# The table of powers moved from VectorE to GpSimd, one recurrence tile computed earlier, and the last norm worked in pairs of tiles

## What was changed

Opening: VectorE stops after the first power and signals GpSimd, which computes all further powers and the input factors (the same 38 or so instructions on the same tiles) ahead of its coefficient tiles. VectorE goes on with the first four doublings and half of the fifth, and waits for the table only ahead of `s5_f1(0)`. `s5_uu(0)` and `s5_f1(1)` move ahead of the modulation columns.

Last norm: instructions on VectorE take two tiles of the half at once (512 elements a partition), the gain is applied by ScalarE as the scale of its shift instruction. In the second half all eight tiles are summed ahead of the mean, with the sign turned, ScalarE squares the mean, TensorE forms the centred tiles 4 to 7 in PSUM by an identity product plus the mean, and VectorE finishes tiles 6 and 7 itself.

```diff
@@ -430,6 +431,14 @@
 
             return PS[:, 4 * (p % 2) + 2 * h + i // 2, (i % 2) * H2:(i % 2) * H2 + H2]
 
+        def twice(a):
+            return a.rearrange("p (o n) -> p o n", o=1).broadcast_to([P, 2, H2])
+        def centred(i):
+            return PS[:, 4 * (N_PAIRS % 2) + 2 + i, :].rearrange("p (m n) -> p m n", m=2)
         HID = {"A": 0, "CV": 22, "B": 30, "C": 52, "D": 84}
 
 
@@ -496,7 +505,10 @@
             sp.wait_ge(nm_l, normed_done(8, 7, 0))
             sp.dma_start(out[:, :, half(0)], X[:, :, half(0)]).then_inc(out_done, 16)
             for k in range(0, KT, 2):
-                sp.wait_ge(nm_l, normed_done(8, k + 1, 1))
+                if k < 6:
+                    sp.wait_ge(nm_l, normed_done(8, k + 1, 1))
+                else:
+                    sp.wait_ge(nm_y, 2)
                 sp.dma_start(out[:, k:k + 2, half(1)], X[:, k:k + 2, half(1)]).then_inc(out_done, 16)
             sp.wait_ge(out_done, 16 * 5)
 
@@ -1108,7 +1120,17 @@
                         last.then_inc(acc_ready, 1)
             last_product(P_HGRNO + 1, 7, KT)
             sq_relu(P_FFN_D, 7, "D")
-            norm_sums(8, 1)
+            b, c = norm_bank(8, 1), half(1)
+            pe.wait_ge(nm_xs, 2 * LN_INDEX[8] + 2)
+            mm(PS[:, b + 1, c], ones_d, nv[:, 0, c], start=True, stop=True).then_inc(nm_mean, 1)
+            pe.wait_ge(nm_sa, square_adds_done(8, 6, 1))
+            mm(PS[:, b, c], ones_d, SQA[:, c], start=True, stop=False)
+            pe.wait_ge(nm_sq, squares_done(8, 7, 1))
+            mm(PS[:, b, c], ones_d, sq[:, 1, c], start=False, stop=True).then_inc(nm_mm, 1)
+            pe.wait_ge(free_dve, N_PAIRS - 1)
+            for i in range(2):
+                mm(centred(i), ones_d, twice(nv[:, 0, c]), start=True, stop=False)
+                mm(centred(i), ident, X[:, 4 + 2 * i:6 + 2 * i, c], start=False, stop=True).then_inc(nm_ctr, 1)
 
 
         @block.scalar
@@ -1170,10 +1192,14 @@
                         nc.scalar.copy(class_half(Hh[:, k, :], h), X[:, k, c].rearrange("p (n r) -> p n r", r=4)).then_inc(nm_h, 1)
                         continue
                     t = tmp[:, k % 4, c]
-                    if n < 8:
-                        A(Hh[:, k, c], t, ACT.Identity, bias=shift(k)).then_inc(nm_h, 1)
+                    if n == 8:
+                        if h and k >= 4:
+                            t = centred(0)[:, k - 4, :]
+                        A(X[:, k, c], t, ACT.Identity, bias=shift(k), scale=LNP[:, 6, k:k + 1]).then_inc(nm_l, 1)
+                        continue
+                    A(Hh[:, k, c], t, ACT.Identity, bias=shift(k)).then_inc(nm_h, 1)
                     if n in LN_INDEX:
-                        A(X[:, k, c], t, ACT.Identity, bias=shift(k)).then_inc(nm_xb if n < 8 else nm_l, 1)
+                        A(X[:, k, c], t, ACT.Identity, bias=shift(k)).then_inc(nm_xb, 1)
 
             def norm(n, shift=None):
 
@@ -1195,10 +1221,13 @@
                     split_half(P_ATTN + 1, 1)
                 else:
                     normed(n, 0, (6, 7), shift)
+                    if n == 8:
+                        act.wait_ge(nm_mean, 2 * LN_INDEX[8] + 2)
+                        A(mu[:, half(1)], PS[:, norm_bank(8, 1) + 1, half(1)], ACT.Square).then_inc(nm_m2, 1)
                     rsqrt_estimate(n, 1)
                 if n in SECOND:
                     split_half(SECOND[n], 0)
-                normed(n, 1, range(KT), shift)
+                normed(n, 1, range(KT - 2 if n == 8 else KT), shift)
                 if n in LN_INDEX and n < 8:
                     act.wait_ge(nm_xb, 16 * (LN_INDEX[n] + 1))
 
@@ -1682,48 +1711,7 @@
             step(TT(ar[:, 1, :], pr[3], cos, ALU.mult))
             link(TT(ai[:, 1, :], pr[3], sin, ALU.mult))
-
-            part = etmp[:, :, :, :, :].rearrange("p c l i h -> p (c l i h)").rearrange("p (x j i) -> p x j i", x=4, i=32)
...
-            step(TS(pr[16], ar[:, 1, :], -1.0, None, ALU.add))
-            square(1)
...
-            products4(ar[:, 1:8, :], ai[:, 1:8, :], rep(QP[:, 0, 0, :], 7), rep(QP[:, 1, 0, :], 7), 7)
-            sums2(QP[:, 0, 1:8, :], QP[:, 1, 1:8, :], 7)
-            dve.sem_inc(s5_s["tab"], 1)
+            TS(pr[16], ar[:, 1, :], -1.0, None, ALU.add).then_inc(s5_s["rot1"], 1)
...
@@ -1739,10 +1727,11 @@
                 step(TT(CS[:, 0, lo:hi, n:2 * n], p0[:, 1], p1[:, 0], ALU.subtract))
                 link(TT(CS[:, 1, lo:hi, n:2 * n], p0[:, 0], p1[:, 1], ALU.add))
 
+            for k in range(4):
+                double(k, 0, 32)
             dve.wait_ge(nm_mm, 8)
             TS(PS[:, 7, :], PS[:, 7, :], RMS_EPS, None, ALU.add).then_inc(nm_v, 1)
-            for k in range(4):
-                double(k, 0, 32)
+            double(4, 0, 16)
             dve.wait_ge(nm_r0, 1)
             link(STT(yv[:, :], yv[:, :], -0.5, PS[:, 7, :], ALU.mult, ALU.mult))
             STT(Rn[:, :], yv[:, :], 1.5, PS[:, 5, :], ALU.add, ALU.mult).then_inc(s5_s["rn"], 1)
@@ -1820,11 +1809,15 @@
                 TT(Gl[:, t, :], PS[:, 7, :], Gh[:, t, :].bitcast(F32), ALU.subtract).then_inc(s5_s["gl"], 1)
 
             dve.wait_ge(bc_in, 16)
+            dve.wait_ge(s5_s["tab"], 1)
             s5_f1(0)
-            double(4, 0, 32)
+            double(4, 16, 32)
+            double(5, 0, 16)
             dve.wait_ge(s5_s["ru"], 1)
-            step(V_.tensor_copy(PS[:, 0, 448:], PS[:, 5, 0:NC_S5]))
-            double(5, 0, 16)
+            link(V_.tensor_copy(PS[:, 0, 448:], PS[:, 5, 0:NC_S5]))
+            dve.wait_ge(xu_in, 16)
+            s5_uu(0)
+            s5_f1(1)
 
             dve.wait_ge(consts_in, 16 * 6)
             dve.wait_ge(s5_s["col"], 1)
@@ -1835,8 +1828,6 @@
             step(V_.tensor_copy(AB_f[:, :, :].rearrange("p a t -> p (a t)"), PS[:, 4, 32:48]))
             TT(ABg[:, :, :], PS[:, 4, 32:48].rearrange("p (o x) -> p o x", o=1).broadcast_to([P, 8, 16]),
                GS[:, P:].rearrange("p (g o) -> p g o", o=1).broadcast_to([P, 8, 16]), ALU.mult).then_inc(s5_s["ab"], 1)
-            dve.wait_ge(xu_in, 16)
-            s5_uu(0)
             dve.wait_ge(s5_s["sel"], 1)
             V_.tensor_copy(AB_U[:, :, :].rearrange("p g a -> p (g a)"), PS[:, 5, P:2 * P]).then_inc(s5_s["abu"], 1)
             sync()
@@ -1848,7 +1839,6 @@
             s5_uu(1)
             dve.wait_ge(rho_done, 1)
             s5_states(0)
-            s5_f1(1)
             for t in range(KT):
                 if t < KT - 1:
                     s5_kf(t)
@@ -1949,8 +1939,12 @@
                     link(STT(nv[:, 0, c], mu[:, c], -1.0, mu[:, c], ALU.mult, ALU.mult))
                     dve.wait_ge(nm_mm, 8 + halves_done(n, h))
                     STT(nv[:, 2, c], PS[:, b, c], eps, nv[:, 0, c], ALU.add, ALU.add).then_inc(nm_v, 1)
-                    for k in range(AHEAD):
-                        step(TT(tmp[:, k % 4, c], X[:, k, c], mu[:, c], ALU.subtract))
+                    if n == 8:
+                        for k in (0, 2):
+                            step(TT(tmp[:, k:k + 2, c], X[:, k:k + 2, c], twice(mu[:, c]), ALU.subtract))
+                    else:
+                        for k in range(AHEAD):
+                            step(TT(tmp[:, k % 4, c], X[:, k, c], mu[:, c], ALU.subtract))
                 else:
                     dve.wait_ge(nm_mm, 8 + halves_done(n, h))
                     TS(nv[:, 2, c], PS[:, b, c], eps, None, ALU.add).then_inc(nm_v, 1)
@@ -1968,8 +1962,6 @@
                 t = tmp[:, k % 4, c]
                 if n in LN_INDEX:
                     if k >= AHEAD:
-                        if n == 8 and k >= 4:
-                            dve.wait_ge(nm_l, normed_done(8, k - 4, h))
                         link(TT(t, X[:, k, c], mu[:, c], ALU.subtract))
                     STT(t, t, gain(k), Rn[:, c], ALU.mult, ALU.mult).then_inc(nm_t, 1)
                 elif bias is None:
@@ -1977,9 +1969,38 @@
                 else:
                     STT(t, X[:, k, c], gain(k), Rn[:, c], ALU.mult, ALU.mult).then_inc(nm_t, 1)
 
+            def last_pair(k):
+                c = half(0)
+                t = tmp[:, k % 4:k % 4 + 2, c]
+                if k >= 4:
+                    dve.wait_ge(nm_l, normed_done(8, k - 3, 0))
+                    link(TT(t, X[:, k:k + 2, c], twice(mu[:, c]), ALU.subtract))
+                TT(t, t, twice(Rn[:, c]), ALU.mult).then_inc(nm_t, 2)
+            def last_half():
+                b, c = norm_bank(8, 1), half(1)
+                dve.wait_ge(nm_mm, 8 + halves_done(8, 1))
+                dve.wait_ge(nm_m2, 1)
+                STT(nv[:, 2, c], PS[:, b, c], LN_EPS, mu[:, c], ALU.add, ALU.subtract).then_inc(nm_v, 1)
+                for k in (0, 2):
+                    step(TT(tmp[:, k:k + 2, c], X[:, k:k + 2, c], twice(PS[:, b + 1, c]), ALU.add))
+                dve.wait_ge(nm_r0, 1 + halves_done(8, 1))
+                newton(Rn[:, c], nv[:, 2, c], mu[:, c], nv[:, 1, c])
+                for k in (0, 2):
```

(66 more changed lines are left out.)

## The computation

```python
def s5_mixer(h, a_re, a_im, log_step, b_re, b_im, c_re, c_im, d, w_out):
    lr = jnp.minimum(a_re, -1e-4); li = a_im; dt = jnp.exp(log_step)[:, None]
    mag = jnp.exp(lr * dt)
    abr, abi = mag * jnp.cos(li * dt), mag * jnp.sin(li * dt)
    den = lr * lr + li * li
    qr = ((abr - 1.0) * lr + abi * li) / den
    qi = (abi * lr - (abr - 1.0) * li) / den
    bbar = (qr + i qi) * (b_re + i b_im)                # complex
    x_t = (abr + i abi) * x_(t-1) + bbar @ u_t          # along the tokens, 64 groups of 64 states
    y = gelu(Re(c @ x) + d * h)
    val, gate = jnp.split(y @ w_out, 2, axis=-1)
    return val * jax.nn.sigmoid(gate)

def layer_norm(x, g, b):
    mu = jnp.mean(x, axis=-1, keepdims=True)
    var = jnp.mean(jnp.square(x - mu), axis=-1, keepdims=True)
    return (x - mu) * lax.rsqrt(var + LN_EPS) * g + b

# first_block:  layers S5 + swiglu, short convolution + swiglu, rms_norm
# second_block: layers attention + squared-relu MLP, HGRN2 + squared-relu MLP; the very last line:
x = layer_norm(DEEPNORM_ALPHA * x + y, ln_ffn_g[i], ln_ffn_b[i])
```

## Baseline

| | before |
|---|---|
| median of three runs | 2675.83 us (2673.01 to 2679.43) |
| profiled execution | 2675.05 us, span 2673.3 us |
| PE busy | 2624.0 us, 98% of the span |
| DVE busy | 1473.9 us, 55% |
| ACT busy | 1050.8 us, 39% |
| POOL busy | 105.1 us, 4% |
| mean granted TensorE clock | 0.993 |

### Profiler output for the unedited kernel

One profiled execution on the slowest core, in us unless ns is written; L12 is line 12 of the kernel. 1 busy time (PEld: TensorE's weight loads), 2 busy tenths in 40 slices (PEclk: granted clock), 3 DMA queues, 4 the chain that ended last, 5 costly groups with the idle time before them and its releaser, 6 DMA issues.

```text
span 2673.3 us, 38084 instructions
## 1 busy us (share of the span) xinstructions
PE 2624.0 (98%) x15914; PEld 2217.3 (83%) x15914; DVE 1473.9 (55%) x2218; ACT 1050.8 (39%) x1496; POOL 105.1 (4%) x118
## 2 busy tenths in 40 slices
PE   6999999999999999999999999999999999999997
PEld 3689888888898888888888888988888988988887
DVE  8878555555463333365555555744336777833335
ACT  4535222233342222255555555523223665522223
POOL 5610000000000000000000000000000000000000
PEclk8999999999999999999999999999999999999998
DMA  6074555423322222222222222132222122232220
GB/s 244 2 285 166 199 195 198 186 71 95 110 95 95 95 97 104 99 71 72 77 78 72 73 81 81 56 126 95 95 95 79 57 86 95 79 111 95 95 95 32
DMA packets 46246, 282.89 MB, mean 106 GB/s; under 512 B 6129, under 2 KB 8561, under 8 KB 20098
## 3 DMA queue, kind: packets, MB, share of 16 engines
q1 hardware_dynamic: 40146, 238.02, 25.9%
q0 software_dynamic: 5936, 42.51, 4.3%
HBM read 278.41 MB, written 2.10 MB: 105 GB/s over the span
## 4 chain that ended last, share of the span: by engine, by line
PE 85%; DVE 9%; ACT 3%; DMA 2%; issue 1%; SPq 0%; POOL 0%; DVEq 0%; ACTq 0%
PE PS L653 17%; PE PS L655 17%; PE PS L654 17%; PE PS L788 4%; PE PS L790 4%; PE PS L789 4%; PE PS L877 2%; PE PS L625 1%; PE PS L817 1%; PE PS L818 1%; PE PS L819 1%; PE PS L746 1%; PE PS L745 1%; PE PS L744 1%; DMA adab<-adaw 1%
## 5 line engine op out<-in xcount | busy, mean ns | idle before, releaser
L653 PE MATMUL PS<-Hl,Wh 128*128 128x512 f32 x1256 | 489.0, 389 | 0.8 <-DVE Wl L1582 0.7
L654 PE MATMUL PS<-Hh,Wl 128*128 128x512 f32 x1256 | 488.7, 389 | 0.0
L655 PE MATMUL PS<-Hh,Wh 128*128 128x512 f32 x1256 | 488.6, 389 | 0.0
L1145 ACT CAST Wh<-raw 128x2048 fp32r<-128x2048 f32 (+2 forms) x156 | 281.3, 1848 | 402.9 <-PE PS L655 380.7
L1582 DVE TENSOR_TENSOR Wl<-raw,Wh 128x2048 fp32r<-128x2048 f32 (+2 forms) x160 | 347.1, 2209 | 68.1 <-ACT Wh L1145 67.7
L653 PE MATMUL PS<-Gl,Wh 128*128 128x512 f32 x880 | 342.5, 389 | 0.0
L654 PE MATMUL PS<-Gh,Wl 128*128 128x512 f32 x880 | 342.4, 389 | 0.0
L655 PE MATMUL PS<-Gh,Wh 128*128 128x512 f32 x880 | 342.3, 389 | 0.0
L653 PEld LDWEIGHTS PS<-Hl,Wh 128*128 128x128 f32 x1256 | 235.7, 188 | 50.3 <-DVE Wl L1582 1.4
L655 PEld LDWEIGHTS PS<-Hh,Wh 128*128 128x128 f32 x1256 | 235.7, 188 | 48.9
L654 PEld LDWEIGHTS PS<-Hh,Wl 128*128 128x128 f32 x1256 | 235.7, 188 | 48.9
(11 more groups left out here) (436 smaller groups left out, 4783.6 us busy)
## 6 DMA issues: line engine op xcount, KB each, us to landing
raw<-wstream SPq DMA_DIRECT2D x152, 1024.0 KB, 6.4
raw<-wstream SPq DMA_DIRECT2D x64, 768.0 KB, 4.5
adab<-adaw POOLq DMA_DIRECT2D x40, 1024.0 KB, 5.6
raw<-wstream SPq DMA_DIRECT2D x20, 512.0 KB, 3.7
raw<-adap SPq DMA_DIRECT2D x4, 1024.0 KB, 10.9
ada_land<-adap SPq DMA_DIRECT2D x4, 1024.0 KB, 19.0
X<-xT SPq DMA_DIRECT2D x1, 2048.0 KB, 8.3
XU<-xU SPq DMA_DIRECT2D x1, 1536.0 KB, 16.2
```

The source lines that it names most:

```text
L653: mm(o, Wh[:, s, c0:c0 + P], xl[:, k, :], start=k == 0, stop=False)
L654: mm(o, Wl[:, s, c0:c0 + P], xh[:, k, :], start=False, stop=False)
L655: last = mm(o, Wh[:, s, c0:c0 + P], xh[:, k, :], start=False, stop=k == kt - 1)
L1145: nc.scalar.copy(w_high(p, h, widths[h]), raw[:, h, 0:widths[h]]).then_inc(split_h, 1)
```

## Timing with the edit

About level: a run takes 0.18% less time than it did.

| | before | after |
|---|---|---|
| median | 2676.13 us (20 runs) | 2671.32 us (2669.67 to 2674.4, 20 runs) |
| ratio to before | | 0.9982, 95% interval 0.9976 to 0.9988 |
| span of the profiled execution | 2673.3 us | 2669.3 us |
| PE busy | 2624.0 us | 2625.1 us |
| DVE busy | 1473.9 us | 1467.4 us |

The kernel is 4.8 us faster (2676.13 - 2671.32), with an interval of about 3.2 to 6.4 us by the ratio; the profiled pair differs by 4.0 us. The two traces can be laid side by side at three places: where the FIR part of unit 0 starts, where the last dense matmul starts, and the end.

What follows compares the result with a forecast made beforehand. The prediction took TensorE (PE busy 98% of the span) to bound the kernel between its two ends, so only the opening and last norm could move the end: 2675.8 - 2.8 - 1.0 = 2672.0 us, range 2668.0 to 2677.0.

Steps and rivals of the forecast that it cites:

- the band of 0.2%: Whole kernel: a time within 0.2% of the kernel before, chance 0.64; faster by over 0.2% had 0.30, slower 0.06.
- the sum: Whole kernel: 2675.8 us less 2.8 for the opening and 1.0 for the last norm gives 2672.0 us.
- The opening, forecast at 2.8 us: Opening: the product with the states of unit 0 follows them directly, at about 52.4 instead of 55.23 us.
- The chain: Opening: with the tile computed early, the product follows the states directly; the TensorE-bound recurrent stage then carries the shift.
- The price of the powers on GpSimd: Opening: powers of about 2,940 elements in some 38 instructions take GpSimd 10 to 12 us; table at 25 to 27.
- The time to spare on VectorE: Opening, before 39.02 us: VectorE, idle 0.49 us there before, has roughly 2 us to spare even with the moved tile.
- The last norm, forecast at 1.0 us: Last norm: VectorE ends near 2669.3 despite about 1.3 us idle; with two stores ready together, about 1 us gained.
- The way to a slower kernel that I had named: Opening: large fixed cost of small GpSimd instructions, powers of 25 us, opening loses 7 us net, time 2682 us; slower 0.06.

## Looking back

### Why the prediction was right, and what in it was wrong

**The main cause.** The change moved the computation of one coefficient tile (the imaginary part for unit 1) from behind the states of unit 0 to a place ahead of the modulation columns, and with it TensorE's transposes of that tile. VectorE had no room there before (0.49 us of idle time); with the powers on GpSimd and the tile not yet moved it stood idle 3.79 us there. The input product of unit 0 moved along; it took 0.6 us, and right behind its old place VectorE had waited 0.55 us for TensorE, so by these rows its move freed nothing; it was not tried alone. TensorE's product with the states of unit 0 then started at 52.75 instead of 55.23 us and took 1.96 us instead of 3.46, and TensorE, busy 98% of the span, carried that to the end: the last dense matmul came 3.8 us earlier. With the opening alone changed, the kernel took 2670.99 us against 2676.67 (another 21 runs of the old kernel); with the last norm alone changed, 2676.33. The whole change measured 2671.32 us against 2676.13.

**The time.** I forecast 2672.0 us, 0.14% less, inside the band of 0.2%; it came to 2671.32, 0.18% less. That the sum came so near is in part luck: the opening was forecast too small by 1.2 us in the traces and the last norm too large by 0.8, and the two misses nearly cancel.

**The opening, forecast at 2.8 us, gave 4.0 us in the profiled pair.** The chain was right: behind the states no tile and no transposes any more, and a recurrent stage that carries the shift to the end. The earlier start of the product is the forecast 2.8 us, once the 0.35 us are set aside by which the landed weights came later in the profiled run after. What I left out is the clock, another 1.5 us. I took the product with its old length of 3.46 us as its cost; its 32 instructions take 1.91 to 1.97 us in every later unit. TensorE had stood idle 4.89 us ahead of the transposes, and the granted clock was 0.50 (1.2 GHz) from 55.0 to 58.0 us; in the changed kernel, with 1.49 us of idle time, it stayed at 1.00 (2.4 GHz). With nine matmuls that compute nothing put into that gap of the old kernel, the product took 1.96 us there too, so the idle time was the cause and not the operands. All eight profiled runs agree: 3.46 to 3.68 us behind 4.0 to 6.6 us of idle time, 1.96 us where the longest idle time just ahead was 1.5 us. The Trainium skill states in "TensorE: Matmul & The Clock Gate", Part 1, that the throttled state is the default and activity releases it. The traces agree, at 3.46 us behind idle time against 1.96 us behind the filler for the same instructions.

**The price of the powers on GpSimd was forecast at 10 to 12 us and measured 11.6.** The cost for each element, 2.1 ns from a row of 512 elements, and a small allowance for each instruction were enough: 32 elements took 0.23 to 0.25 us, 224 took 0.67. The count was off: they are 32 instructions and not some 38, so the allowance came to some 0.17 us each ((11.6 - 6.2) / 32, with 6.2 us for 2,944 elements).

**The time to spare on VectorE, forecast at 2 us, was not there.** VectorE reached the modulation columns at 39.82 us, when they had been ready for half a microsecond (the small matmuls ended at 39.24). The room was there: 3.79 us, as the run with the tile put back shows. The step that failed is what was put into it. I took the moved tile at 2.05 us, as it had been, and it took 3.65; and I left out the input product of unit 0, 0.60 us, which moved along. The tile's first two instructions read two operands from SBUF; with GpSimd idle they took 0.69 and 0.68 us, with GpSimd at work 1.26 and 1.75, each ending 0.55 us behind the GpSimd instruction that it ran beside. The Trainium skill ("GPSIMD Engine Reference", section 1, Specifications) states that GpSimd and VectorE share their SBUF interfaces, with contention where a VectorE instruction has two inputs in SBUF; the traces agree, at the numbers just given. It cost nothing here, because TensorE took up the selection (the matmuls that need VectorE's result) only at 40.96, behind its transposes, and VectorE had that result at 40.68. With the tile put back behind the states and GpSimd still computing the powers, the same contention was on the path: the tile took 3.67 us, and the FIR part of unit 0 began 2.8 us later than in the kernel before.

**Neither half of the opening's change does it alone.** The start of the FIR part of unit 0 was 59.70 us before, 58.42 with the tile early and the powers on VectorE, 62.47 with the powers on GpSimd and the tile late, and 55.73 with both. The first, the third and the last of these had the small matmuls of the modulation columns in 1.05 us and can be compared directly. The second had them in 1.87 us, but they ended at 37.96 and VectorE came to them only at 42.31, so that this cost it nothing. Its gain of 1.3 us is the full clock (1.5 us) less a start 0.2 us later. The second and the third are single runs. Early tile and free VectorE together give what neither gives: the tile out of TensorE's way brings the full clock, and the powers out of VectorE's way bring the earlier start.

**The last norm, forecast at 1.0 us, gave 0.2.** Both of its terms were mis-sized. I had the work end 1.3 us sooner (2669.3 instead of 2670.61), and it ended 0.9 us sooner, counted from the last dense matmul: the stall of VectorE behind the square of the mean was 1.50 us where I had 1.3, and ScalarE, whose last tiles the sum left out, ended 0.2 us behind VectorE. With that square put ahead of ScalarE's last two tiles of the first half the stall was gone, and the end came 1.1 us sooner after the last matmul. For the stores the sum left some 0.3 us (1.3 - 1.0), and they gave back 0.7: two of them become ready within 0.2 us, the second is issued 0.44 us after all work has ended, its issue takes 0.50 instead of 0.37 us, and the span ends 2.5 us after that issue instead of 2.3. So of 0.9 us gained, 0.2 reached the end. How the store would do from another queue or as one of both wasn't tried.

**The way to a slower kernel that I had named,** a large fixed cost of small GpSimd instructions and powers of 25 us, did not come about: they took 11.6.

### What to carry to other kernels

How long a TensorE instruction takes right after a long idle time of TensorE is no measure of its cost: look at the granted clock of its window, and compare the same instruction in a later round, before pricing what an earlier start is worth. When work is moved to GpSimd to free VectorE, price what stays on VectorE anew, wherever it reads two operands from SBUF while GpSimd is at work. And where two tiles become ready together at the very end, count the issue of both stores, and place the small instruction that releases the next stage ahead of the bulk work on its engine.

### What the runs showed of the hardware that I had not expected

- The same opening code, with edits only in the last norm, started the FIR part of unit 0 at 59.70 or 62.56 us in the old form and at 55.73 or 57.34 in the new one. The eight instructions of 4 columns for the modulation columns took 1.05 us in the earlier and 1.87 in the later of each pair, and the transposes behind them 0.63 or 1.09 us; by the selection behind these the later runs were 1.6 and 1.35 us late. It came in both kernels, and part of the scatter between runs (4.7 us in the changed kernel, 6.4 in the old one) may lie there; that share wasn't measured.
- VectorE instructions of 512 elements with both operands in SBUF took between 0.68 and 1.75 us. The slow ones ran beside a GpSimd instruction that had started earlier, and ended some 0.55 us behind its end. At 26.48 us, where both engines started one at the same time, VectorE's took 0.70 us and GpSimd's 1.65 instead of 1.10.
- With nine matmuls into an unused bank in the idle time of 4.89 us, the granted clock was 1.00 from 52 to 60 us, and the old kernel took 2673.66 us against 2676.66, one run each; in the traces the last dense matmul came 1.4 us earlier.
- The 2,600 us behind the opening did not pass every shift on unchanged: with the powers on VectorE the last dense matmul gained 1.0 us more than the FIR part of unit 0, and with the tile put back late it lost 4.7 us more, with a wait of 3.57 us and half clock behind it near 226 us. The causes stay open.
